# Router logits from raw rows, with the norm's scale and the modulation folded into the router's weights

## What was changed

- The router's weights and the row of biases are loaded earlier, on the sync engine's queue, into the constants' space. VectorE multiplies them by the modulation's scale (`w_gain`) and by its shift (`w_shift`, summed to one row with the bias added), ahead of the last adds into x. A matmul with ones turns that sum into `logit_bias`.
- TensorE transposes the raw rows of x, each quarter when it is added. ScalarE copies tile 0's columns and VectorE tile 1's.
- The logits are computed transposed: the weights, padded to 32 columns, are stationary, and four column groups of 32 take the four k of a half. A matmul with `fold` (four identities of 32 stacked) turns them back and adds the four groups. The root's inverse scales them and `logit_bias` is added.
- The scaling of the rows, which the gather needs, goes to ScalarE, behind the logits.
- The group's choice and the top two within every group run as two interleaved chains; a wait names the step that it needs.
- The zeroing of the four banks moves ahead of the choice's wait. The places take two matmuls, the counts two more with an event of their own.
- `pick` of the first pair is built before the rounds, the other tables, the gates and `pick_g`. TensorE loads the number of rounds after the first gather; the loop waits for ScalarE's half of the selected rows only where it is used.

```diff
+            pe.wait_ge(*W("route_shift", 1))           # inside the last output block, after tile 0
+            mm(ps[:, 7, 0:20], ones, shift_sum).then_inc(S("route_bias"), 1)
...
-            norm_transposes("n5", 4)
-            normed("n5")
-            pe.wait_ge(*W("route_in", 80))
             for t in range(TT):
-                for k in range(KT):
-                    mm(ps[:, 0, 32 * t:32 * t + 20], hall[:, 1, k, t * P:(t + 1) * P], w_route[:, k, :],
-                       start=k == 0, stop=False)
-                m = mm(ps[:, 0, 32 * t:32 * t + 20], ones[0:1, :], row_f[:, 1024:1044], start=False)
+                for c in range(2):
+                    pe.wait_ge(*W("x4_done", 2 * t + c + 1))
+                    if t == 1 and c == 1:
+                        pe.wait_ge(*W("route_c0", 1))
+                    quarter = x[:, t, c * 512:(c + 1) * 512].rearrange("q (p k) -> q k p", k=4)
+                    for k in range(4):
+                        m = pe.transpose(ps[:, 4 + 2 * t + c, k * P:(k + 1) * P], quarter[:, k, :], ident)
+                    m.then_inc(S("n5_turned"), 1)
+            pe.wait_ge(*W("route_w", 1))
+            for t in range(TT):
+                pe.wait_ge(*(W("n5_cols_v", 2) if t else W("n5_cols_a", 2)))
+                for c in range(2):
+                    for g in range(4):
+                        m = mm(ps[32 * g:32 * g + 32, 2 * t, 0:P], w_gain[:, 4 * c + g, :],
+                               x4_t[:, 4 * c + g, t * P:(t + 1) * P], start=c == 0, stop=c == 1, group=True)
+                m.then_inc(S("logits_t"), 1)
+            for t in range(TT):
+                pe.wait_ge(*(W("logits_kept_v", 1) if t else W("logits_kept_a", 1)))
+                m = mm(ps[:, 1, 32 * t:32 * t + 20], logits_t[:, t * P:(t + 1) * P], C("fold")[:, 0:20])
             m.then_inc(S("logits"), 1)
+            pe.wait_ge(*W("zeros", 1))
+            for b in range(4):
+                m = mm(ps[:, 4 + b, :], zero_blk, cst[:, 0:512], stop=False, group=True)
+            m.then_inc(S("gathered"), 1)
             pe.wait_ge(*W("chosen", 1))
...
-            mm(ps[:, 1, 0:16], before, sel[:, 0, :])
-            mm(ps[:, 1, 16:32], before, sel[:, 1, :], stop=False)
-            mm(ps[:, 1, 16:32], ones, sel[:, 0, :], start=False)
-            mm(ps[:, 1, 32:48], ones, sel[:, 0, :], stop=False)
-            mm(ps[:, 1, 32:48], ones, sel[:, 1, :], start=False).then_inc(S("places"), 1)
-            pe.wait_ge(*W("zeros", 1))
-            pe.wait_ge(*W("x4_done", 4))
-            for b in range(4):
-                m = mm(ps[:, 4 + b, :], zero_blk, cst[:, 0:512], stop=False, group=True)
-            m.then_inc(S("gathered"), 1)
+            mm(ps[:, 1, 0:32], before, rt(4), stop=False)
+            mm(ps[:, 1, 16:32], ones, sel[:, 0, :], start=False).then_inc(S("places"), 1)
+            mm(ps[:, 0, 32:48], ones, sel[:, 0, :], stop=False)
+            mm(ps[:, 0, 32:48], ones, sel[:, 1, :], start=False).then_inc(S("places"), 1)
...
 # scalar engine
-            norm("n5")
-            norm_cols("n5", lambda k: mod(3, k), lambda k: mod(2, k), 4)
+            act.wait_ge(*W("route_bias", 1))
+            f(logit_bias, ps[:, 7, 0:20], ACT.Copy).then_inc(S("route_c0"), 1)
...
+            for t in range(TT):
+                act.wait_ge(*W("n5_inv", t + 1))
+                f(xn[:, t, :].rearrange("q (c k p) -> q c k p", c=2, k=4),
+                  x[:, t, :].rearrange("q (c p k) -> q c k p", c=2, k=4), ACT.Copy,
+                  scale=rstd[:, t:t + 1]).then_inc(S("n5_scaled"), 1)
 # vector engine
+            tt(w_gain[:, :, 0:20], w_route, of_mod(3), ALU.mult).then_inc(S("route_w"), 1)
+            link(tt(w_shift, w_route, of_mod(2), ALU.mult))
+            link(v.tensor_reduce(shift_sum, w_shift.rearrange("p k n -> p n k"), AX_X, ALU.add))
+            tt(shift_sum[0:1, :], shift_sum[0:1, :], row_f[:, 1024:1044], ALU.add).then_inc(S("route_shift"), 1)
...
+            e = step(v.tensor_reduce(g8(12), of_expert, AX_X, ALU.max))
+            g = step(v.tensor_reduce(r1(2), of_group, AX_X, ALU.max))
+            after(e)
+            e = step(tt(e44(14), of_expert, b44(12), ALU.is_equal))
+            after(g)
```

More of the change, by code:

```diff
@@ L56, in _columns @@
     return _at[0]
-for _n, _w in (("ident", 128), ("eps", 2), ("ones", 128), ("dft_d", 256), ("dft_n", 1024), ("iota", 64), ("rev", 16), ("half", 2), ("neg_half", 2),
+for _n, _w in (("ident", 128), ("eps", 2), ("ones", 128), ("dft_d", 256), ("dft_n", 1024), ("iota", 64), ("rev", 16), ("fold", 32), ("half", 2), ("neg_half", 2),
                ("causal", 384), ("head_mean", 128), ("neg_tri", 128), ("neg_ones", 128), ("causal_add", 384),
@@ L101, in constant_table @@
     put("half", half)
+    put("fold", i[:, None] % 32 == np.arange(32)[None, :])
     put("neg_half", -half)
@@ L165, in build @@
             "act_tail": [("dft_mid", 4), ("gates_sig", 2), ("heads_hi", 2), ("y_mix_hi", 4),
-                         ("route_exp", 2)],
+                         ("route_c0", 1), ("route_exp", 2)],
             "pe_mix": [("lora_w", 2), ("lora_a", 2), ("lora_g", 2), ("kk_ms", 2), ("bonus_sum", 2),
@@ L170, in build @@
             "pe_rms": [("sbo_ms", 2), ("y_mean", 2), ("y_var", 2)],
-            "pe_tail": [("dft_1", 4), ("heads_ss", 4), ("dft_2", 2), ("logits", 1), ("places", 1), ("moe_sum", 2),
+            "pe_tail": [("dft_1", 4), ("heads_ss", 4), ("dft_2", 2), ("route_bias", 1), ("logits_t", 2), ("logits", 1), ("places", 2), ("moe_sum", 2),
                         ("final_gain", 1)],
@@ L177, in build @@
             "dve_tail": [("lam_prod", 1), ("head_gain", 1), ("y_four", 2), ("y_mix", 4),
-                         ("route_max", 1), ("route_diff", 1), ("chosen", 1), ("tables", 10), ("rounds", 1)],
+                         ("route_w", 1), ("route_shift", 1), ("n5_inv", 2),
+                         ("route_max", 1), ("chosen", 1), ("route_diff", 1), ("tables", 10), ("rounds", 1)],
         }
@@ L432, in build @@
         SLOTS = 64
-        w_route, row_f = A(9, 160).rearrange("p (k n) -> p k n", k=KT), A(9, 1044, 160)[0:1, :]
+        past = CONSTS["causal"][0] + P
+        row_f, zero_blk = cst[0:1, past:past + 1044], cst[:, past + 1044:past + 1172]
+        w_route = cst[:, past + 1172:past + 1332].rearrange("p (k n) -> p k n", k=KT)
+        logits_t = cst[:, past + 1332:past + 1588]
+        w_gain = c_pad
+        w_shift, shift_sum = A(9, 160).rearrange("p (k n) -> p k n", k=KT), A(9, 20, 160)
+        logit_bias, logit = A(9, 20, 192), A(9, 64, 224).rearrange("p (t n) -> p t n", t=TT)
+        x4_t = hall[:, 1]
         h_sel = A(0).rearrange("p (k n) -> p k n", k=KT)
@@ L437, in by_twos @@
             return m.rearrange(f"q (c {order}) -> q c f p", c=2, f=2)
-        y_e = A(2)
+        y_e = A(10)
         pick, pick_g = (A(3, 256, j).rearrange("p (t n) -> p t n", t=TT) for j in (0, 256))
-        pick_t = A(3, 256, 512).rearrange("p (t n) -> p t n", t=TT)
+        pick_t = cst[:, past + 1588:past + 1844].rearrange("p (t n) -> p t n", t=TT)
         pos_tab, gate_tab = A(4, 136), A(4, 136, 136)
@@ L444, in build @@
         rt = lambda j, n=32: A(8, n, 32 * j)
-        zero_blk = A(7, 128)
         EPS_COL, LNX_COL = C("eps")[:, 0:1], C("eps")[:, 1:2]
@@ L513, in _ @@
                 load(N_AO + c, c256("w_attn_out_2", c))
+            sp.wait_ge(*W("w_used", N_FO))
+            for at_, n, name in ((0, 4, "w_router_group_2"), (4, 16, "w_router_expert_2")):
+                for c in range(2):
+                    sp.dma_start(w_route[:, 4 * c:4 * c + 4, at_:at_ + n],
+                                 a[name].rearrange("(c p k) n -> c p k n", c=2, p=P)[c]).then_inc(S("route_in"), 16)
+            sp.dma_start(row_f, a["rows"][:, 0:1044]).then_inc(S("route_in"), 16)
             for c in range(4):
@@ L599, in _ @@
                     S("gates_biased"), 1)
-            pool.wait_ge(*W("x4_done", 4))
+            pool.wait_ge(*W("att_o", 8))
+            pool.wait_ge(*W("w_used", N_AO + 2))
             pool.memset(y_e, 0.0).then_inc(S("y_kept_v"), 1)
@@ L1166, in _ @@
                         m.then_inc(S("tile_0"), 1)
+                        pe.wait_ge(*W("route_shift", 1))
+                        mm(ps[:, 7, 0:20], ones, shift_sum).then_inc(S("route_bias"), 1)
                 m.then_inc(S("w_used"), 1)
-            norm_transposes("n5", 4)
-            normed("n5")
-            pe.wait_ge(*W("route_in", 80))
             for t in range(TT):
-                for k in range(KT):
-                    mm(ps[:, 0, 32 * t:32 * t + 20], hall[:, 1, k, t * P:(t + 1) * P], w_route[:, k, :],
-                       start=k == 0, stop=False)
-                m = mm(ps[:, 0, 32 * t:32 * t + 20], ones[0:1, :], row_f[:, 1024:1044], start=False)
+                for c in range(2):
[9 more added lines that the diff above has]
+                pe.wait_ge(*(W("n5_cols_v", 2) if t else W("n5_cols_a", 2)))
+                for c in range(2):
+                    for g in range(4):
```

(156 more changed lines are left out.)

2 lines of the change are left out of this document (added).

## The program it belongs to

```python
x_lat = x_lat + g1 * mix_l
h2_l = modulate(rmsnorm(x_lat, norm2_g[l]), sh2, sc2)      # h * (1 + scale) + shift
x_lat = x_lat + g2 * hier_moe(h2_l, ...)

def hier_moe(h, w_rg, b_rg, w_re, b_re, w1, w3, w2):
    lg = t @ w_rg + b_rg                                   # 4 groups
    g_sel = argmax(lg); w_grp = softmax(lg)[g_sel]
    le = (t @ w_re + b_re).reshape(-1, 4, 4)               # 16 experts
    top_v, top_i = top_k(le[g_sel], 2)
    w_top = softmax(top_v) * w_grp
    # each token goes to two experts of its group, gates from w_top
    y = (silu(t @ w1e) * (t @ w3e)) @ w2e                  # every expert e
```

## Baseline

| what | value |
|---|---|
| median of 3 runs | 1222.18 us (1222.1 to 1230.9) |
| the profiled execution's own time | 1223.93 us |
| its span | 1221.1 us |
| TensorE busy | 1154.0 us (95%) |
| VectorE busy | 606.3 us (50%) |
| ScalarE busy | 443.6 us (36%) |
| chain of waits: last add into x starts | 941.75 us |
| chain: logit matmuls start | 949.62 us |
| chain: VectorE's choice starts | 957.85 us |
| chain: TensorE after the choice starts | 962.79 us |
| chain: first turn of the expert loop starts | 976.35 us |
| chain: one turn's longest stretch starts at | 998.16, 1026.77, 1055.38 us |
| DMA from 960 to 970 us and from 1060 to 1100 us | 1 and 422 GB/s |

### One profiled run, no edit

One profiled execution on the slowest core, in us unless ns is written; L12 is line 12 of the kernel. 1 busy time (PEld: TensorE's weight loads), 2 busy tenths in 40 slices (PEclk: granted clock), 3 DMA queues, 4 the chain that ended last, 5 costly groups with the idle time before them and its releaser, 6 DMA issues.

```text
span 1221.1 us, 20581 instructions
## 1 busy us (share of the span) xinstructions
PE 1154.0 (95%) x8864; PEld 930.8 (76%) x8864; DVE 606.3 (50%) x766; ACT 443.6 (36%) x530; POOL 52.8 (4%) x37
## 2 busy tenths in 40 slices
PE   6999999997989989999999999999798799999996
PEld 6999998997767749999999999888696544444443
DVE  5554456698544366545454662676585411111114
ACT  6343335642531136333334332665743211111112
POOL 0000000350032100000000000000000000000000
PEclk9999998998989999999999999999999699999999
DMA  9656565453655653656552442433155489999991
GB/s 344 206 181 197 174 198 163 139 171 105 241 215 176 238 189 131 198 173 199 177 189 88 138 148 95 138 104 104 38 171 208 173 330 423 423 421 422 422 422 57
DMA packets 119845, 254.30 MB, mean 208 GB/s; under 512 B 6097, under 2 KB 91361, under 8 KB 107234
## 3 DMA queue, kind: packets, MB, share of 16 engines
q1 hardware_dynamic: 116464, 248.53, 56.7%
q10 hardware_dynamic: 3314, 4.78, 1.1%
HBM read 252.24 MB, written 1.06 MB: 207 GB/s over the span
## 4 chain that ended last, share of the span: by engine, by line
PE 87%; DVE 8%; ACT 4%; issue 1%; DMA 0%; ACTq 0%; DVEq 0%
PE ps L637 51%; PE ps L618 33%; ACT arena L1282 2%; PE ps L625 1%; DVE ring_r L1765 1%; PE ps L1086 1%; DVE arena L2035 1%; DVE arena L1911 1%; ACT arena_r L1282 1%; ACT L1282 1%; DVE arena L1907 0%; DVE arena L1917 0%; DVE x L2196 0%; DVE arena L1914 0%; DMA cst<-in_consts 0%
## 5 line engine op out<-in xcount | busy, mean ns | idle before, releaser
L637 PE MATMUL ps<-hall_r,arena_r 128*128 128x256 f32 x1664 | 303.6, 283 | 2.7 <-DVE hall_r L1771 1.9
L1765 DVE TENSOR_TENSOR ring_r<-ring,arena_r 128x2048 fp32r<-128x2048 f32 x90 | 205.9, 2291 | 195.3 <-ACT arena_r L1282 193.1
L637 PE MATMUL ps<-arena_r 128*128 128x256 f32 (+1 forms) x1280 | 289.5, 321 | 6.0 <-DVE arena_r L2146 5.7
L637 PEld LDWEIGHTS ps<-hall_r,arena_r 128*128 128x128 f32 x1664 | 260.9, 191 | 5.1 <-issue 1.7
L637 PE MATMUL ps<-hall_r,ring_r 128*128 128x256 f32 x880 | 249.8, 284 | 0.0
L1282 ACT ACTIVATE arena_r<-ring 128x2048 fp32r<-128x2048 f32 x100 | 190.6, 1913 | 162.0 <-PE ps L637 152.5
L618 PE MATMUL ps<-arena 64*64 64x32 f32 (+10 forms) x2432 | 236.3, 309 | 3.7 <-issue 1.5
L637 PEld LDWEIGHTS ps<-arena_r 128*128 128x128 f32 x1280 | 211.8, 189 | 24.9 <-DVE arena_r L2146 6.1
L1282 ACT ACTIVATE arena<-ps 128x512 f32<-128x512 f32 (+4 forms) x146 | 85.7, 600 | 393.4 <-PE ps L637 210.2
L618 PEld LDWEIGHTS ps<-arena 128*64 128x64 f32 (+3 forms) x2432 | 148.1, 147 | 86.7 <-issue 75.5
L637 PEld LDWEIGHTS ps<-hall_r,ring_r 128*128 128x128 f32 x880 | 167.8, 191 | 0.9
(11 more groups left out here) (205 smaller groups left out, 933.4 us busy)
## 6 DMA issues: line engine op xcount, KB each, us to landing
ring<-in_w_in SPq DMA_DIRECT2D x35, 1024.0 KB, 5.1
ring<-in_w_exp_gate SPq DMA_DIRECT2D x32, 1024.0 KB, 11.9
arena<-in_w_exp_down SPq DMA_DIRECT2D x32, 1024.0 KB, 11.5
ring<-in_w_mod SPq DMA_DIRECT2D x24, 1024.0 KB, 5.6
ring<-in_ffn_gate SPq DMA_DIRECT2D x22, 1024.0 KB, 5.3
ring<-in_ffn_up SPq DMA_DIRECT2D x22, 1024.0 KB, 5.4
ring<-in_ffn_down SPq DMA_DIRECT2D x22, 1024.0 KB, 5.0
ring<-in_w_exp_up SPq DMA_DIRECT2D x16, 1024.0 KB, 14.4
```

Of the source, the lines that this page charges most:

```text
L637: m = pe.matmul(out_, w[i], h[j], start=start and i + j == 0, stop=stop and j == 1, skip_group_check=group)
L1765: tt(lo(n), slot(n), hi(n), ALU.subtract).then_inc(S("w_lo"), 1)
```

## A guess before measuring

The serial hand-over from last add to expert loop bounds the change: 0.3 + 0.9 + 0.7 + 3 + 1.4 + 5 + 1.0 + 1.4 + 3.7 + 1.9, together 19.3 us for 33.9, 14.6 less: 1207.5 us, between 1203.5 and 1212.

## On the chip

Faster: a run takes 1.2% less time than it did.

The changed kernel takes 1210.35 us (median of 4 runs, 1208.09 to 1211.14) beside 1223.1 us for the kernel before on the same chip (4 runs, 1222.1 to 1230.9): ratio 0.988, 95% interval 0.9855 to 0.9904, or 12.75 us less. The profiled execution took 1211.14 us with a span of 1209.3 us, 11.8 us under the span before.

What follows compares the result with a forecast made beforehand.

Steps and rivals of the forecast that it cites:

- the stage is serial: Last add into x to expert loop: a serial hand-over, no weight stream, sets the end; its 33.9 us count in full.
- the loop moves with it: Expert loop behind the hand-over: same work, weight loads released by its own matmuls, so savings move the end one for one.
- The way from the last add to the loop's start: Last add into x to the expert loop's start: all terms together 19.3 us for 33.9, 14.6 us less.
- The logits were put at 3 us: Router logits behind the last add: 32 stationary columns in four column groups, a copy and two folds, 3 us against 8.2.
- transposes queueing in front of them: TensorE ahead of the logits: 1.4 us for the queue of transposes in front of them.
- Choice and zeroing: Behind the logits: zeroing under VectorE's chain of 3.4 us; 5 us kept for both, as the clock was 0.52 there.
- select and issue: Last term of the sum, behind the gather and before the expert loop: 1.9 us.
- a way to the other side: Strongest counter-case: zeroing and gather at half clock, loop starts cold, router's loads delay output weights; 1224 us, no chance given.
- Building the pick first: Behind the places: positions and picks take 1.4 us, since the gates' table and picks no longer stand ahead.
- narrow stationary blocks overlap: Logit matmuls: narrow blocks overlap, as in the loop's 64-column matmuls, where records of 512 columns, 128 in all, take 24.52 us.
- the front of the stage: Terms up to the logits: bias matmul 0.3, transposes 0.9, copy 0.7, logits 3, queue of transposes 1.4 us.
- places and picks: Between choice and gather: places 1.0 us, positions and picks 1.4 us.

## Afterwards

### Why the prediction was right, and where its steps were off

The main cause: the logits come 12.3 us sooner. In the kernel before, 15.4 us lie between the end of the last add into x and the end of the logits (942.44 to 957.82): scaling, transposes, scale and shift, then 8.20 us of matmuls at a granted clock of 0.50. In the changed kernel it is 3.1 us (945.37 to 948.46) at a clock of 1.00. With the tokens put back as the stationary operand, on the raw rows still, the logits came 6.1 us behind the add and the kernel took 1216.54 us instead of 1210.35; so about 3 of the 12.3 us belong to the turned matmuls, and about 9 are left for the rest of the new order, raw rows and folded weights. These 9 are read from the traces and not from a run of their own. The clock alone does not make them: the old order with TensorE's gaps filled by dummy matmuls had its logits 11.9 us behind the add, 3.5 us sooner than without.

The second cause is the work between the logits and the end of the gather, 9.1 us for 16.7, and in it the zeroing ahead of the choice: put back, the stretch from the last add to the end of the loop's first part (the first turn's gate and up matmuls) was 4.0 us longer in its trace and the kernel took 1213.9 us, a time whose interval overlaps the changed kernel's. Between the gather and the loop the changed kernel then loses 2.4 us: 4.25 for 1.87.

Point by point:

- That the stage is serial, and that the loop moves with it, was right. The loop's later turns are unchanged, 28.61 us each in both traces, and from the end of the loop's first part to the end of the span it is 227.1 us for 227.0.
- The way from the last add to the loop's start was forecast at 19.3 us for 33.9, and took 16.5. The logits were put at 3 us, with 1.4 for transposes queueing in front of them; eight narrow matmuls of the second tile, a copy and two folds took 1.5 (946.95 to 948.45), and there was no queue: the first tile's eight transposes take 1.11 us, and TensorE then waited for the adds. Choice and zeroing were put at 5 us because the clock had been 0.52; the clock stayed up and they took 3.4 (948.45 to 951.83), VectorE's chain, as long as had been estimated, with the zeroing ending at about the same time beside it.
- The failed step is the term "select and issue", put at 1.9 us, which is what lay between the gather and the loop in the kernel before (974.48 to 976.35). It took 4.25 us (957.59 to 961.84). The number of rounds was ready at 954.49, but it is counted on one semaphore behind the ten tables, nine of which the change moved behind it, and TensorE's wait for it was met only by the last table at 960.51. With a semaphore of its own for the rounds and nothing else changed, the loop started as the gather ended and the kernel took 1204.44 us: 5.9 us that the change had earned and did not collect.
- Left out was what the idle 4.25 us do to the clock: 0.54 and 0.78 in the two 5 us windows from 960 us, and a first part of 20.37 us for 17.72. The forecast named a cold start of the loop only as a way to the other side. With the wait gone the first part took 17.72 us again, at a clock of 1.00. The Trainium skill, in "TensorE: Matmul & The Clock Gate", section "HAM oscillation — how this bites in real kernels", says that a TensorE left waiting between pieces of work is throttled again and starts the next piece cold, and pays this anew each time. The trace agrees: 2.65 us.
- Building the pick first was put down as part of the gain. As built it is worth nothing: with all tables and rounds ahead of the pick again, the kernel took 1209.93 us. In the changed kernel the gather starts 3.8 us earlier than there, and the loop then waits for the same last table. With the rounds on their own semaphore the early pick does count.
- That narrow stationary blocks overlap was right: eight matmuls with 32 stationary columns in four column groups, 16 records, took 0.64 us, while the gather's records, as wide but with 128 stationary columns, take 3.84 us for 32. By the Trainium skill, same page, section "Packing small matmuls — row/col tiling", matmuls whose outputs lie in distinct column groups run at the same time; the trace agrees, 0.64 us for what would be 1.92 at the gather's rate. The shorter weight loads have a part in this. But at the rate of the 512-column zeroing with the clock at 1.00 (3.60 us for eight records) the 16 records would take 1.8 us one after another, an estimate from those records, so they overlapped.
- The total came out at 12.75 us where 14.6 were forecast, and that it came so near is in part luck, since misses cancel. About 2.9 us too much was reserved for the front of the stage, 1.6 for choice and zeroing and 0.5 for places and picks; the wait and the cold start then took 2.35 and 2.65 more at its end, which leaves 14.8 us. Of these 14.8 us, 2.9 went again ahead of the last add: in them are 0.27 for the bias matmul, 1.5 of scatter from earlier in the kernel, and 1.2 in TensorE's output stage, which began behind a gap of 4.2 us (0.3 before) at a clock of 0.66. That the router's loads left ScalarE's queue and so let TensorE run ahead into that gap is what the order of the records suggests; it was not tested.

### What to carry to other kernels

Where several events share one counting semaphore, an instruction moved ahead of or behind another changes what each wait means: list the events in the order in which they are raised, and compare it with the order in which they are counted. A wait of TensorE in front of dense work can be paid twice, once in its own length and once in the clock behind it (4.25 and 2.65 us here), so move work that has to be done anyway (here the zeroing) into TensorE's waits. When a step is taken off the path, look at once at what it was hiding: taking the zeroing off the path in the old order left 3.6 us of VectorE's tables bare.

### What the runs showed of the hardware

TensorE's clock can fall while its records are without a gap. Sixteen matmuls with 128 stationary and 20 moving columns (32 records, 5.42 us) ran in a stretch that was busy for 5.86 of 5.86 us, and the granted clock was 0.68 there and 0.69 behind it. With the same 16 matmuls over 120 columns the clock was 1.00, and they took 3.73 us: more columns, less time. That pair is one trace each; the old order with filled gaps shows the same fall, its first 20-column tile in 1.86 us and its second in 2.59. In the kernel before, 32 such records and four of the bias ran at 0.50 for 8.2 us and never brought the clock back; it was back only when the zeroing, 512 columns each, had run. So the busy share of TensorE in a profile does not say that its clock is up.
